# Attention blocks: order of ScalarE's copies and place of the merged rows

## The diff under test

ScalarE splits the four exponentials of the second half of the heads: two, then the value copy, then the other two. The query and key copy (`QK`) comes ahead of the copy of the first half's transposed probabilities (`PT`). VectorE adds up the merged rows of block t-4 at the end of iteration t, not between query rotation and the first maximum. TensorE's transposes of them, ScalarE's copy and the store come one iteration later (t-5). Two waits go with that: ScalarE's merge exponential waits for GpSimd's last multiply of the block before, and the first maximum waits for an earlier step of the merge.

```diff
 B_sync, B_QKT_pe, B_merge_pe, B_tensor, B_scalar: merged rows of
-  b = t - 4
+  b = t - 5
...
-        def B_exp_act(a, b, u):
+        def B_exp_act(a, b, u, part=(0, 1, 2, 3)):
             c0 = key0(b)
-            a.wait_ge(*BV.to("nm", b, u))
-            if b:
-                a.wait_ge(*BP.to("PT", b - 1, u))
-            for hh in range(4):
+            if part[0] == 0:
+                a.wait_ge(*BV.to("nm", b, u))
+                if b:
+                    a.wait_ge(*BP.to("PT", b - 1, u))
+            for hh in part:
...
-            ins.then_inc(*BA.by("exp", b, u))
+                if hh == 3:
+                    ins.then_inc(*BA.by("exp", b, u))
...
                     a.wait_ge(*BV.to("dm", b))
+                    if b > 2 * NB:
+                        a.wait_ge(*BG.to("mg", b - 1, 2))
                     a.activation(out=wq[:], in_=dm[:], func=AF.Exp, scale=0.125).then_inc(*BA.by("wq", b))
...
-                    B_exp_act(a, t - 1, 1)
+                    B_exp_act(a, t - 1, 1, (0, 1))
...
                     a.copy(out=Vr[:, t % 4, :], in_=pb[M0_]).then_inc(*BA.by("Vt", t))
                 if 0 <= t - 1 < NQ:
-                    B_PT_act(a, t - 1, 0)
+                    B_exp_act(a, t - 1, 1, (2, 3))
...
                     a.copy(out=QK[:, :, t % 4, :], in_=pbh[T1_].rearrange("p (x t) -> p x t", x=8)).then_inc(*BA.by("QK", t))
+                if 0 <= t - 1 < NQ:
+                    B_PT_act(a, t - 1, 0)
...
                 else:
-                    v.wait_ge(*BV.to("oq", b - 3))
+                    v.wait_ge(*BV.to("mg0", b - 3))
...
                     B_rope_vec(v, 128, pb[M0_], tab, t1q[:], t2q[:], "ropeq", t)
-                if 2 * NB <= t - 4 < NQ:
-                    B_merge3_vec(v, t - 4)
...
                     v.tensor_copy(out=nr[(t - 2) % 3][:, 0, 0:512], in_=pb[M1_]).then_inc(*BV.by("O", t - 2))
+                if 2 * NB <= t - 4 < NQ:
+                    B_merge3_vec(v, t - 4)
```

More of the change, by code:

```diff
@@ L545, in B_QKT_pe @@
             pe.wait_ge(*BG.to("qb", t))
-            if t >= 2 * NB + 4:
-                pe.wait_ge(*BA.to("oaT", t - 4))
+            if t >= 2 * NB + 5:
+                pe.wait_ge(*BA.to("oaT", t - 5))
             elif t:
@@ L557, in B_merge_pe @@
         def B_merge_pe(pe, b):
-            t = b + 4
+            t = b + 5
             pe.wait_ge(*BV.to("oq", b))
@@ L610, in B_tensor @@
                     B_proj_pe(pe, t, 1)
-                if 2 * NB <= t - 4 < NQ:
-                    B_merge_pe(pe, t - 4)
+                if 2 * NB <= t - 5 < NQ:
+                    B_merge_pe(pe, t - 5)
                 if t < NQ:
```

## The computation

```python
A_GROUPS = ((128, 1), (512, 4), (2048, 16))        # (window, dilation); 8 heads of 64
for g, (window, dilation) in enumerate(A_GROUPS):
    q, k, v = (t.reshape(Bn, T, 8, 64) for t in a_parts[3 * g:3 * g + 3])
    q, k = rope(q, pos), rope(k, pos)
    # blocks of 128 queries of one stream against their own 128 keys and the 128 before
    s = einsum('bgnqhd,bgnkhd->bgnhqk', qb, kb) * HEAD_DIM ** -0.5
    p, lse = masked_softmax(s, valid)
    outs.append(einsum('bgnhqk,bgnkhd->bgnqhd', p, vb)); lses.append(lse)
alpha = softmax(stack(lses), axis=0)
o_a = sum(alpha * stack(outs), axis=0)             # the merge of the three groups
# then RWKV-7 time mixing, gates, output projection, SwiGLU FFN
```

## Where the time went without the edit

| what | value |
|---|---|
| median of 3 runs | 2299.3 us (2294.8 to 2306.1) |
| profiled execution, its time | 2296.7 us |
| its span, slowest core | 2295.2 us (cores 2270.5 to 2295.2) |
| busy over the span: TensorE, VectorE, ScalarE, GpSimd | 88%, 55%, 44%, 27% |
| 80 to 225 us: TensorE, VectorE, ScalarE busy; granted clock | 125.8, 88.6, 87.5 us of 145; 0.99 |
| 230 to 405 us: the same | 160.3, 112.6, 115.2 us of 175; 1.00 |
| 420 to 580 us: the same | 127.6, 124.5, 86.9 us of 160; 0.87 |
| chain that ended last, whole span | TensorE 71%, VectorE 10%, ScalarE 4% |

### Profiler output for the unedited kernel

How to read it: one execution, slowest core, us unless ns; L and a number is a source line. 1 busy time by engine, 2 the same in 40 slices (tenths; PEclk the granted TensorE clock), 3 DMA queues, 4 the chain that set the end, 5 groups by cost and what they waited for, 6 DMA issues and landing times.

```text
span 2295.2 us, 63713 instructions; the slowest of 8 cores (2270.5 to 2295.2 us)
## 1 busy us (share of the span) xinstructions
PE 2026.3 (88%) x22795; PEld 1153.8 (50%) x22795; DVE 1267.6 (55%) x2112; ACT 999.7 (44%) x2275; POOL 625.6 (27%) x793
## 2 busy tenths in 40 slices
PE   2789999887668999989999996799999999999998
PEld 1455444433234665556666665545444455555443
DVE  3565665787666887777878784443344422222222
ACT  4566676655445666556666653311222311111111
POOL 0344333343332443534344433101001121111000
PEclk9999999988878999989999996689999999999999
DMA  9832612631120001341010007450333365443232
GB/s 234 182 110 97 136 43 63 138 111 48 50 73 25 27 13 32 40 68 31 24 31 16 18 10 128 80 117 19 121 120 65 102 99 61 57 56 42 74 112 81
DMA packets 152175, 169.64 MB, mean 74 GB/s; under 512 B 74524, under 2 KB 120220, under 8 KB 151232
## 3 DMA queue, kind: packets, MB, share of 16 engines
q1 hardware_dynamic: 66848, 122.27, 16.7%
q0 software_dynamic: 85024, 43.29, 15.4%
HBM read 157.95 MB, written 50.88 MB: 91 GB/s over the span
## 4 chain that ended last, share of the span: by engine, by line
PE 71%; DVE 10%; issue 8%; ACT 4%; DMA 4%; POOL 3%; DVEq 0%; SPq 0%; ACTq 0%; POOLq 0%
PE ps L1303 27%; PE ps L2867 13%; PE ps L2745 8%; PE ps L2910 7%; PE ps L477 6%; DVE t_nr L751 3%; PE ps L2730 2%; POOL t_kb L708 2%; DMA t_Axst<-x 1%; ACT t_Pq L640 1%; PE ps L1434 1%; PE ps L507 1%; DMA num_scr<-t_nr 1%; PE ps L2514 1%; DVE t_t2k L737 1%
## 5 line engine op out<-in xcount | busy, mean ns | idle before, releaser
L1303 PE MATMUL ps<-t_hc,t_Wr 128*128 128x512 bf16 (+1 forms) x864 | 211.8, 391 | 24.0 <-DMA t_bo<-bo 15.1
L477 PE MATMUL ps<-t_W,t_hT 128*128 128x512 bf16 x768 | 194.1, 404 | 5.9 <-ACT t_Vr L676 2.1
L2969 DVE TENSOR_TENSOR t_actT<-t_sgl,ps 128x410 bf16<-128x410 f32 (+1 forms) x110 | 64.1, 582 | 233.8 <-PE ps L2867 233.8
L640 ACT ACTIVATE t_Pq<-ps,t_nm 128x256 bf16<-128x256 f32 (+1 forms) x384 | 158.8, 440 | 49.3 <-DVE t_mx L759 23.3
L2867 PE MATMUL ps<-t_hF,t_WG 128*128 128x410 bf16 (+1 forms) x880 | 170.9, 336 | 1.0 <-DMA t_WG<-w_gate 0.9
L2867 PE MATMUL ps<-t_hF,t_WU 128*128 128x410 bf16 (+1 forms) x880 | 170.9, 336 | 0.6 <-DMA t_WU<-w_up 0.6
L2910 PE MATMUL ps<-t_Wd,t_actT 128*128 128x512 bf16 (+1 forms) x748 | 161.8, 379 | 0.0
L2919 ACT ACTIVATE t_sgl<-ps 128x410 f32<-128x410 f32 (+1 forms) x110 | 56.4, 513 | 240.1 <-PE ps L2867 240.1
L649 ACT COPY t_Pk<-ps 128x1024 bf16<-128x1024 bf16 (+1 forms) x96 | 82.4, 858 | 146.3 <-PE ps L527 146.3
L2053 DVE TENSOR_TENSOR t_NW<-ps,t_NW 128x512 bf16<-128x512 f32 x128 | 88.4, 690 | 91.3 <-ACT t_NW L1968 61.9
L1303 PEld LDWEIGHTS ps<-t_hc,t_Wr 128*128 128x128 bf16 (+1 forms) x864 | 79.0, 100 | 117.8 <-issue 39.2
(11 more groups left out here) (401 smaller groups left out, 4332.7 us busy)
## 6 DMA issues: line engine op xcount, KB each, us to landing
t_hc<-hT_scr SPq DMA_DIRECT2D x12, 1024.0 KB, 8.7
kv_p<-t_kv SPq DMA_DIRECT2D x21, 512.0 KB, 2.6
num_scr<-t_nr SPq DMA_DIRECT2D x32, 264.0 KB, 3.0
t_nr<-num_scr SPq DMA_DIRECT2D x16, 528.0 KB, 3.9
t_Axst<-x SPq DMA_DIRECT2D x16, 512.0 KB, 12.2
t_Rx<-x SPq DMA_DIRECT2D x16, 512.0 KB, 4.9
x_scr<-t_Rx SPq DMA_DIRECT2D x16, 512.0 KB, 2.9
t_Yx<-x_scr SPq DMA_DIRECT2D x16, 512.0 KB, 4.1
```

Source lines behind the costliest of these rows:

```text
L477: ins = pe.matmul(pb[M1_ if j == 1 else M0_], lhsT=hT[:, kc, tok0:tok0 + d * 127 + 1:d], rhs=W3[k % 2][j][:, kc, :], start=(kc == 0), stop ...
L640: ins = a.activation(out=Pq[u][:, hh, c0:256], in_=pb[4 + 2 * u + hh % 2][:, hh // 2 * 256 + c0:hh // 2 * 256 + 256], func=AF.Exp, scale=0 ...
L1303: return pe.matmul(out, lhsT=lhsT, rhs=rhs, start=start, stop=stop, skip_group_check=True)
```

## A guess before measuring

With the merge last, VectorE was to limit the third group's blocks. The merge's 19 us and the second group's 3 us sum to 22 us off 2299.3, so 2277 us, range 2264 to 2292.

## Timing with the edit

Run time went down by 1.2%.

| | before | after |
|---|---|---|
| time | 2299.3 us | 2271.9 us |
| ratio of the two, 95% interval | | 0.988 (0.986 to 0.991) |
| profiled execution, its time | 2296.7 us | 2270.2 us |
| its span, slowest core | 2295.2 us | 2268.7 us (cores 2251.2 to 2268.7) |
| busy: TensorE, VectorE, ScalarE, GpSimd | 88%, 55%, 44%, 27% | 89%, 56%, 44%, 28% |

The kernel is 1.2% faster. The time came out of the attention stage, most of it out of the third group.

The account below looks back on a forecast made before the run.

Parts of the forecast that it names:

- The adds leave the chain of waits: Third group: merged rows moved last take 2.5 us off the chain; VectorE then sets the limit, 11.3 us without a break.
- 11.5 us a block: Third group, blocks without sample work: 11.5 us estimated, 2.1 us less each; six such blocks give 12.6 us.
- the four with sample scores: Third group, four blocks with sample scores, where VectorE idled only 0.65 us: 0.8 us less each, 3.2 us.
- The second group's 3 us: Second group: projection waits for the value copy; two exponentials fewer ahead take most of 4.9 us of waits, say 3 us.
- where nothing moves: First group of the attention stage: bound by VectorE and GpSimd's key sum, so no gain there.
- The probability copy has slack: ScalarE's probability copy, now after the key copy, has slack: its reader comes after a projection and the scores.
- The tail keeps its length: End of the attention stage: its length stays the same despite the later merge.
- The rows to merge have slack: Third group: the later input of the rows to merge still has more than a block of slack.
- The way to the other side: Last merge add stretches 2.5 us beside GpSimd's multiplies, row inputs add 1 us: 12 blocks lose, about 2313 us; slower 0.05.

## Looking back

### Why the prediction was right in its sum, and where its terms missed

It forecast 2277 us, 22 us less; measured were 2271.9 us, 27.4 us less. The main cause of the outcome is the place of the two adds of merged rows in VectorE's order. With the merge moved alone the kernel took 2282.3 us beside 2302.1 us, with ScalarE's copies moved alone 2294.8 us, which is not told from no change. With the adds put back behind the query rotation and all the rest of the change kept, it took 2294.6 us and the third group kept its 13.6 us a block. A plain block below is one of the third group without sample work.

- **The adds leave the chain of waits, and VectorE, no longer the projection, sets the length: right, with one thing open.** A plain block fell from 13.6 to 10.9 us. A useless add of 0.6 us at its end lengthened it by 0.6 us after, and by nothing before. But VectorE's last add also waits for GpSimd's multiplies: in the block of 10.9 us it idled 0.52 us there, and both adds took 0.92 to 0.93 us where 0.69 us is their shortest. By these numbers I estimate that up to 1 us of the block is GpSimd's; no run separates the two.
- **11.5 us a block: mis-sized, 10.9 us.** The 11.3 us of unbroken work read from the trace held waits that came with the old order: 0.17 us before the last add and before the first maximum, and a last add of 1.5 us that takes 0.9 to 1.3 us in its new place. So four plain blocks gave 10.2 us where 8.4 us were forecast, and the four with sample scores 5.2 us where 3.2 us were, at 12.3 us each. An unbroken run of an engine is an upper bound of its work.
- **Missing in the forecast: TensorE's granted clock.** With the adds in their old place it was 0.87 or 0.88 in nearly all blocks of the third group, and it was back at 1.00 in most with the adds last. The rows have start and end, length, busy times and, third from the end, the granted clock. Before, a plain block of core 1 and a block with sample scores of core 0:

```profile
500.87:514.52 13.65, 10.95 (x82) 5.15 (x80) 10.13 (x19) 7.67 (x22) 5.40 (x4) 0.87 0.45 144
442.40:455.22 12.82, 9.34 (x79) 4.53 (x79) 11.64 (x22) 7.67 (x22) 5.86 (x5) 1.00 0.25 74
```

  After, a block with sample scores of core 1 and two plain blocks of core 3:

```profile
438.25:450.58 12.33, 9.67 (x66) 4.44 (x64) 11.32 (x21) 7.45 (x22) 5.53 (x4) 0.86 0.21 66
471.03:482.31 11.28, 9.27 (x68) 4.66 (x65) 10.05 (x19) 7.78 (x22) 5.53 (x4) 0.85 0.21 58
482.31:493.27 10.96, 10.40 (x92) 5.20 (x90) 9.63 (x18) 7.68 (x22) 5.54 (x4) 1.00 0.91 291
```

  In a plain block the move brings 2.3 us at the low clock already (13.6 to 11.3 us), and the clock 0.3 to 0.5 us more. In a block with sample scores the old order took 13.6 us at 0.87 and 12.8 us at 1.00, the new one 12.3 us at either: 0.8 us of its 1.3 us went with the clock. In the 12.8 us VectorE never idled for over 0.17 us, so the other 0.5 us is its own shorter work in the new order. The clock rose with the adds moved and not with ScalarE's order, so it belongs to the same cause; but the forecast had no term for it.
- **The second group's 3 us: too little, 5.2 us.** The trace put 4.9 us of TensorE's idle time down to the value copy. The forecast took part of that, for no reason in a row. With the value copy alone moved the group gave 1.3 us; the rest needed the query and key copy ahead too.
- **The first group, "where nothing moves": wrong.** It gave 0.24 us a block, 2.2 us in ten blocks, also with the value copy moved alone. Before, the value copy ended at 180.34 us on core 1, between the start and the end of the key transposes, and the chain did not show it. TensorE's own rows do, before and then after (PEld is the weight load):

```profile
180.03 0.38 PE L554 MATMUL ps<-t_identb,t_kb 128*128 128x128 bf16 x4 [0.66 <-POOL t_kb L708]
...
180.45 0.21 PEld L477 LDWEIGHTS ps<-t_W,t_hT 128*128 128x128 bf16 x2 [0.21 <-issue]
180.48 0.41 PE L477 MATMUL ps<-t_W,t_hT 128*128 128x512 bf16 x1
```

```profile
178.84 0.38 PE L554 MATMUL ps<-t_identb,t_kb 128*128 128x128 bf16 x4 [0.80 <-POOL t_kb L714]
179.01 0.43 PEld L477 LDWEIGHTS ps<-t_W,t_hT 128*128 128x128 bf16 x3
179.06 0.60 PE L477 MATMUL ps<-t_W,t_hT 128*128 128x512 bf16 x2
```

  From the transposes' start to the projection's first matmul it was 0.45 us, and is 0.22 us: the first weights are loaded while the transposes still run, since the wait for the value copy has been met before they start. The Trainium skill says so in "TensorE: Matmul & The Clock Gate", in the section on the array's architectural detail: the engine's queue can take weight loads ahead of matmuls in flight. The trace agrees where the wait was met early, and the gain there is these 0.23 us.
- **"The probability copy has slack": wrong in the blocks around the sample softmax.** The step named only its reader in the main loop. The sample scores' transposes share its bank. With ScalarE's order alone those three blocks took 3.2 us more than before, and with the probability copy put ahead again nothing more. In the change ScalarE's order costs 1.8 us of the merge's gain there (41.9 us against 40.1 us with the merge alone). The forecast had 5.1 us for these three blocks and 2.6 us came.
- **"The tail keeps its length": wrong.** From the last block's query rotation to the last copy of merged rows it took 47.7 us before and 47.0 us after, so 0.7 us came where the forecast had 2.1 us for the last block. On core 1 the stretch ahead of the sample value product got 3.7 us shorter (21.6 to 17.8 us) and the rest longer: from that product to the last merged rows' store 26.7 us (607.98 to 634.66) before and 30.0 us (582.30 to 612.25) after. The product's own 24 matmuls are 0.9 us of it, 11.07 and 11.99 us. For the rest I have only an argument: the last adds now come behind more of the last blocks' work.
- **The rows to merge have slack: right.** VectorE waited for their load at most once on a core, at the start of the group, 1.2 to 2.9 us before and 2.2 to 3.6 us after, and in no later block.
- **The way to the other side, an add stretched beside GpSimd's multiplies and late row inputs:** it did not come. The last add took 1.28 us in the median against 1.50 us before.
- **Not foreseen: the store of merged rows.** On five cores ScalarE waited 1.2 to 3.1 us, once, for a store before it could refill the buffer, and the block took up to 13.7 us instead of 10.9. On core 1 the store was issued at 492.03 us, 3 us behind the last of the sample value cache loads, and took 13.0 us. Before, no core had that wait. With the merge alone moved four cores had it (0.3 to 3.2 us), and with the adds put back in their old place none.

The terms that came out too small (the plain and scored blocks by 3.8 us, the second group by 2.2 us, the first group by 2.2 us) sum to about 8 us, and the softmax blocks and the end took back some 4 us of it. So the stage gave 26.3 us where 22 us were forecast, and the time fell 5 us below the forecast, within its range. That it came so near is in part luck: misses of both signs cancelled in part, and the clock's share was not in the sum.

### What to carry to other kernels

In an engine's fixed order, put work that nobody awaits soon behind the last instruction that somebody does, at the point where the engine idles. Before moving a copy later, list all users of the bank it empties, also those that come once and not in each block. After such a move the next limit is the engine's own work or what its last instruction waits for, here GpSimd's multiplies; a test that puts work behind both shows that there is no room, but not which of the two it is.

### What the runs showed of the hardware

A small VectorE instruction can cost as much as a large one. The 128x24 multiply of merge weights took 0.66 to 0.68 us in nearly every block, and 0.18 us in the tail, where GpSimd had nothing to do. In the block at 457 us of the changed kernel, core 1:

```profile
456.60 1.27 POOL L714 TENSOR_TENSOR t_kb<-t_t1k,t_t2k 128x512 bf16<-128x512 f32 x1 [3.33 <-DVE t_dm L774]
...
457.24 0.67 DVE L780 TENSOR_TENSOR t_wq<-t_wq,t_dsum 128x24 f32<-128x24 f32 x1
458.05 3.00 POOL L723 TENSOR_TENSOR t_nr<-t_nr,t_wq 128x512 f32<-128x512 f32 x2 [0.18 <-DVE t_wq L780]
```

The multiply ends at 457.91 us, 0.04 us after GpSimd's key sum. The last merge add of before, 1.51 us from 475.70 us, likewise ran 0.56 us past the end of GpSimd's query sum:

```profile
475.07 1.58 POOL L706 TENSOR_TENSOR t_qb<-t_t1q,t_t2q 128x512 bf16<-128x512 f32 x1 [1.97 <-DVE t_t2q L737]
```

The Trainium skill tells of it in "SBUF — State Buffer", section "SBUF: two separate sides": VectorE with two SBUF inputs and a GpSimd instruction that reads SBUF need the same port pair, and the one that starts first holds it for its whole instruction while the other is blocked. These rows agree in their ends; no run took GpSimd's instruction away in such a block.
